# Second half of a hybrid decoder layer: V before K and Q, K's moves on ScalarE's queue, and part of the fixed copies on ScalarE

## The diff under test

In the second half the V blocks come before K and Q. The norm of the first half's last output block is cut into quarters, which VectorE does between its reads of the first four V blocks. ScalarE writes the X tile's fixed parts (masks, meta keys, meta values) in both halves, in a step `fixed` and in `carry`. ScalarE's queue moves K in the second half, and in the first half the meta keys arrive with the others and are copied. The values part of the X tile is done in its own step, earlier. A turn of the embedded rows comes after the product y of its step. The output product waits for each merged block by itself. A bank is now taken as the least recently used of its pool. The diff, cut to its core:

```diff
@@ -78,16 +81,23 @@
 
+    def use(self, b):
+        self.clock += 1
+        self.used[b] = self.clock
+
     def z(self, key, tile=None):
-        self.zc += 1
-        self.bank[key] = self.zpool[self.zc % len(self.zpool)]
+        b = min(self.zpool, key=lambda i: self.used[i])
+        self.use(b)
+        self.bank[key] = b
         if tile is not None:
...
         self.sc += 1
-        self.bank[key] = 3 + self.sc % 3
+        b = 3 + self.sc % 3
+        self.use(b)
+        self.bank[key] = b
 
@@ -103,11 +113,13 @@
     def move(self, key):
-        self.number("move", key)
+        if key[1] == "q":
+            self.number("move", key)
         self.add("move", key)
...
         self.number("rope", key)
+        self.ropes.append(key)
         self.add("rope", key)
@@ -278,8 +290,6 @@
                     self.add("x_again", (ps, "e", 1))
-                if 11 <= s <= 18:
-                    self.add("emb_turn", s - 11)
                 if 10 <= s <= 17:
@@ -287,6 +297,10 @@
                 self.add("wo", (ps, (s - w0) // 4, (s - w0) % 4))
+
+        def turn(step):
+            if ps == 0 and 13 <= step <= 20:
+                self.add("emb_turn", step - 13)
 
@@ -335,27 +349,33 @@
             self.add("consts", 0)
+            self.add("fixed", 0)
             k_chunk(2)
             q_chunk(0, 0, 1)
+            self.add("values", 0)
             q_tiles(0, 1)
...
             self.add("carry", 0)
-            self.add("values", 0)
         else:
+            self.w((ps, "v"), wide=True)
+            self.add("tables", 1)
+            for b in range(9):
+                v_block(b)
+                if b < 4:
+                    self.add("norm", (0, 7, b))
+                if b == 4:
+                    self.add("stored", (0, 7))
+            self.add("fixed", 1)
+            self.add("values", 1)
             k_tiles()
-            self.add("tables", 1)
             k_chunk(0)
...
                 q_chunk(0, p, 1)
-            self.w((ps, "v"), wide=True)
-            for b in range(9):
-                v_block(b)
             self.add("carry", 1)
-            self.add("values", 1)
 
@@ -423,8 +443,10 @@
             y_tile(1, c)
+            turn(2 * c)
             side(2 * c + 1)
             y_tile(0, c)
+            turn(2 * c + 1)
 
@@ -668,6 +691,20 @@
             return [i for i, (a, n) in enumerate(CHUNKS_M[ps]) if a <= token + OFFS[ps] < a + n][0]
+
+        def move_keys(w, e, key):
+            ps = key[0]
+            sig, d = move_of(key), ab[plan.nth["rope", key] % 2]
+            cs, n = CHUNKS_M[ps][key[2]]
+            c1 = 128 + cs - OFFS[ps]
+            w.wait_ge(dve_rope, key + (5,))
+            if ps == 1:
+                w.wait_ge(pe_z, (0, "o", 7, 3))
+            for kh in range(4):
+                for a in range(2):
+                    for half in range(2):
+                        r0 = half * 64 + a * 32
+                        e.dma_start(out=KT[r0:r0 + 32, kh, c1:c1 + n], in_=d[kh * 32:kh * 32 + 32, a, 0:n]).then_inc(sig.sem, sig.step(key, 16))
 
@@ -740,9 +777,9 @@
                     wo = wo01[:, cg] if cg < 2 else wo23[ps][:, cg - 2]
-                    w.wait_ge(dve_y, (ps, "mx", 15, 1))
                     take(b)
                     for kc in range(16):
+                        w.wait_ge(dve_y, (ps, "mx", kc, tb // 4))
                         if kc % 4 == 0:
@@ -868,9 +907,30 @@
                     table("natural_log_exp_and_others")
+                elif kind == "move" and key[:2] == (1, "k"):
+                    move_keys(w, e, key)
+                elif kind == "fixed":
+                    if key == 0:
+                        w.wait_ge(dve_norm, (8, 2))
+                    else:
+                        for tb in range(5, 8):
+                            w.wait_ge(y_out[tb % 3], (0, tb))
+                        w.wait_ge(dve_o, (0, 7, 3))
+                    w.wait_ge(c_in["cstb"], 0)
+                    e.activation(out=MKX[:].rearrange("p a b c -> p (a b) c"), in_=mask_x.unsqueeze(1).broadcast_to([128, 32, 128]), func=AF.Identity).then_inc(
+                        act_const.sem, act_const.step(("masks", key)))
+                    w.wait_ge(dve_v, (0, "vm"))
+                    vm = VM[:].unsqueeze(1)
+                    e.activation(out=VX[0][0:64], in_=vm[0:64].broadcast_to([64, 8, 4, 64]), func=AF.Identity).then_inc(
+                        act_const.sem, act_const.step(("meta values", key, 0)))
+                    e.activation(out=VX[1][64:128], in_=vm[64:128].broadcast_to([64, 8, 4, 64]), func=AF.Identity).then_inc(
+                        act_const.sem, act_const.step(("meta values", key, 1)))
                 elif kind == "carry":
+                    w.wait_ge(dve_carry, "meta keys")
+                    e.activation(out=KX[:, :, :, 64:128], in_=KM[:].unsqueeze(2).broadcast_to([128, 4, 8, 64]), func=AF.Identity).then_inc(
+                        act_const.sem, act_const.step(("meta keys", key)))
                     w.wait_ge(c_in["sink"], 0)
-                    w.wait_ge(dve_carry, ("masks", key))
+                    w.wait_ge(act_const, ("masks", key))
                     for j in range(2):
@@ -1003,6 +1063,16 @@
 
+            def normalise(ps, tb, h, nh):
+                m, c0, c1 = smean[tb % 2], D * h // nh, D * (h + 1) // nh
+                v = ry[tb % 3][:, c0:c1]
+                w.wait_ge(dve_o, (ps, tb, "rstd"))
+                e.scalar_tensor_tensor(out=v, in0=v, scalar=m[:, 0:1], in1=LG[:, c0:c1], op0=ALU.subtract, op1=ALU.mult).then_inc(
+                    dve_o.sem, dve_o.step((ps, tb, h, "c")))
+                w.wait_ge(dve_o, (ps, tb, h, "c"))
+                e.scalar_tensor_tensor(out=v, in0=v, scalar=m[:, 3:4], in1=LB[:, c0:c1], op0=ALU.mult, op1=ALU.add).then_inc(
+                    dve_o.sem, dve_o.step((ps, tb, h)))
+
             for kind, *rest in plan.steps:
@@ -1086,15 +1156,13 @@
                     if ps == 0:
-                        w.wait_ge(move_of((0, "k", 2)), (0, "k", 2))
+                        for c in range(3):
+                            w.wait_ge(move_of((0, "k", c)), (0, "k", c))
                         w.wait_ge(dve_init, "init")
+                        e.tensor_copy(out=KM[:, :, 0:NMETA], in_=KT[:, :, 128 - NMETA:128]).then_inc(dve_carry.sem, dve_carry.step("meta keys"))
+                        w.wait_ge(dve_carry, "meta keys")
                         e.memset(KT[:, :, 0:128], 0.0).then_inc(dve_carry.sem, dve_carry.step("first keys"))
-                        e.memset(Vt[:, 0, :, :], 0.0)
-                        e.memset(Vt[0:64, 1, :, :], 0.0)
                         e.tensor_copy(out=KTP[:], in_=KT[:, :, NT:NT + 128])
-                        w.wait_ge(dve_v, (0, "v", 8))
-                        e.tensor_copy(out=VtP[:, 0, :, :], in_=Vt[:, 8, :, :])
-                        e.tensor_copy(out=VtP[0:64, 1, :, :], in_=Vt[0:64, 9, :, :])
                         w.wait_ge(act_const, "ln")
@@ -1103,28 +1171,32 @@
                         e.tensor_copy(out=KT[:, :, 0:128], in_=KTP[:]).then_inc(dve_carry.sem, dve_carry.step("last keys"))
-                        e.tensor_copy(out=Vt[:, 0, :, :], in_=VtP[:, 0, :, :])
-                        e.tensor_copy(out=Vt[0:64, 1, :, :], in_=VtP[0:64, 1, :, :])
                     if ps == 1:
...
                             w.wait_ge(y_out[tb % 3], (0, tb))
-                        w.wait_ge(dve_o, (0, 7, 0))
+                        w.wait_ge(dve_o, (0, 7, 3))
                         for c in range(2):
...
                     w.wait_ge(dve_carry, ("last keys", "first keys")[1 - ps])
-                    e.tensor_copy(out=KX[:, :, :, 64:128], in_=KM[:].unsqueeze(2).broadcast_to([128, 4, 8, 64]))
                     e.tensor_copy(out=KX[:, :, :, 0:64], in_=KT[:, :, 128:128 + NT].rearrange("p a (b c) -> p a b c", b=8)[:, :, :, 64:128])
...
                         dve_carry.sem, dve_carry.step(("keys", ps)))
-                    w.wait_ge(c_in["cstb"], 0)
-                    e.tensor_copy(out=MKX[:].rearrange("p a b c -> p (a b) c"), in_=mask_x.unsqueeze(1).broadcast_to([128, 32, 128])).then_inc(
-                        dve_carry.sem, dve_carry.step(("masks", ps)))
                 elif kind == "values":
                     w.wait_ge(dve_v, (key, "v", 8))
-                    w.wait_ge(dve_carry, ("masks", key))
-                    vm = VM[:].unsqueeze(1)
-                    e.tensor_copy(out=VX[0][0:64], in_=vm[0:64].broadcast_to([64, 8, 4, 64]))
-                    e.tensor_copy(out=VX[1][64:128], in_=vm[64:128].broadcast_to([64, 8, 4, 64]))
+                    if key == 0:
+                        e.memset(Vt[:, 0, :, :], 0.0)
+                        e.memset(Vt[0:64, 1, :, :], 0.0).then_inc(dve_carry.sem, dve_carry.step(("first values", 0)))
+                        e.tensor_copy(out=VtP[:, 0, :, :], in_=Vt[:, 8, :, :])
```

(79 more changed lines are left out.)

1 line of the change is left out of this document (removed).

## The program it belongs to

```python
h = layer_norm(concat([meta, x]), ln_emb_g, ln_emb_b)
z = h @ w_in + b_in
xr, gr, q, k, v, ga, mg = split(z)
y_a = (rg_lru(causal_depthwise_conv(xr, conv_w, conv_b), ...) * silu(gr)) @ w_rnn_out
q, k = rope(q, pos), rope(k, pos)
o = sliding_window_sink_attention(q, k, v, sinks)
y_b = (o * silu(ga)) @ w_attn_out
g = sigmoid(mg)
out = (g[:, :2048] * y_a + g[:, 2048:] * y_b) @ w_o + b_o
h = layer_norm(alpha * h + out, ln_g, ln_b)
```

## Baseline

| | before |
|---|---|
| time, median of 3 runs | 2391.55 us (2389.67 to 2391.88) |
| the profiled execution: its time | 2390.71 us |
| its span, slowest core (all: 2379.7 to 2389.2) | 2389.2 us |
| TensorE busy | 2279.5 us, 95% |
| VectorE busy | 1329.1 us, 56% |
| ScalarE busy | 806.7 us, 34% |
| TensorE's share of the chain that ended last | 87% |
| mean granted clock of TensorE, core 0 | 0.984 |

### One profiled run, no edit

The page is one execution under the profiler, slowest core; times in us unless marked ns, Lnnn a source line. Parts: engine busy times, 40 slices in busy tenths (PEclk is TensorE's granted clock), DMA queues, the critical chain, the costliest instruction groups (busy, mean ns, idle before and its releaser), DMA issues.

```text
span 2389.2 us, 32636 instructions; the slowest of 8 cores (2379.7 to 2389.2 us)
## 1 busy us (share of the span) xinstructions
PE 2279.5 (95%) x11680; PEld 1080.6 (45%) x11680; DVE 1329.1 (56%) x1742; ACT 806.7 (34%) x1170; POOL 171.9 (7%) x317
## 2 busy tenths in 40 slices
PE   4999998999999999999998999989999999999998
PEld 4534444555544444444445444434444444444443
DVE  7565666688855365111685665678886441111167
ACT  3345466666621123110000646566554111000100
POOL 1000000000000000111000000000000000100100
PEclk9999999999999999999999999999999999999999
DMA  8343332344479977766874433334445895654573
GB/s 223 63 83 73 72 70 53 68 77 70 75 176 220 232 165 134 122 111 118 242 201 90 86 70 69 63 62 75 72 79 106 216 233 97 115 90 78 87 222 124
DMA packets 93506, 279.65 MB, mean 117 GB/s; under 512 B 29332, under 2 KB 40340, under 8 KB 80916
## 3 DMA queue, kind: packets, MB, share of 16 engines
q0 software_dynamic: 44928, 160.45, 40.1%
q1 hardware_dynamic: 48132, 116.59, 14.7%
q10 hardware_dynamic: 288, 0.52, 0.1%
HBM read 388.65 MB, written 37.75 MB: 178 GB/s over the span
## 4 chain that ended last, share of the span: by engine, by line
PE 87%; DVE 5%; issue 2%; ACT 2%; DMA 2%; SPq 1%; DVEq 0%; ACTq 0%; POOL 0%; POOLq 0%
PE ps L700 53%; PE ps L717 17%; PE ps L748 9%; PE ps L823 2%; PE ps L804 1%; DMA s_all<-x 1%; PE ps L808 1%; PE ps L729 1%; SPq L1428 1%; PE ps L780 1%; DVE s_all L1198 1%; ACT s_all L887 1%; DVE s_all L1075 1%; PE ps L787 0%; DVE s_all L999 0%
## 5 line engine op out<-in xcount | busy, mean ns | idle before, releaser
L700 PE MATMUL ps<-s_all 128*128 128x512 bf16 (+2 forms) x6560 | 1406.0, 374 | 34.3 <-DVE s_all L1075 31.5
L700 PEld LDWEIGHTS ps<-s_all 128*128 128x128 bf16 x6560 | 640.2, 99 | 764.5 <-issue 80.3
L717 PE MATMUL ps<-s_all 128*128 128x512 bf16 x2048 | 450.9, 381 | 0.0
L1252 DVE SCALAR_TENSOR_TENSOR s_all<-s_all,ps 128x512 f32<-128x512 f32 x128 | 87.5, 686 | 533.5 <-PE ps L717 532.8
L968 ACT ACTIVATE s_all<-ps,s_all 128x512 f32<-128x512 f32 x128 | 87.7, 687 | 712.7 <-PE ps L700 706.6
L717 PEld LDWEIGHTS ps<-s_all 128*128 128x128 bf16 x2048 | 201.0, 98 | 241.9 <-issue 4.0
L748 PE MATMUL ps<-s_all 128*128 128x512 bf16 x1024 | 221.3, 379 | 3.8 <-DVE s_all L1260 3.8
L1348 POOL DMA_DIRECT2D s_all<-w_in x196 | 106.7, 545 | 1486.1 <-PE ps L700 1441.5
L887 ACT ACTIVATE s_all<-ps 128x1024 bf16<-128x1024 f32 x128 | 123.7, 1018 | 191.7 <-PE ps L780 191.6
L748 PEld LDWEIGHTS ps<-s_all 128*128 128x128 bf16 x1024 | 100.0, 98 | 125.1 <-issue 4.8
L1198 DVE SCALAR_TENSOR_TENSOR s_all<-s_all 128x1040 f32<-128x1040 f32 (+1 forms) x96 | 124.1, 1293 | 10.3
(11 more groups left out here) (113 smaller groups left out, 1691.4 us busy)
## 6 DMA issues: line engine op xcount, KB each, us to landing
s_all<-w_in POOLq DMA_DIRECT2D x196, 512.0 KB, 5.1
s_all<-x SPq DMA_DIRECT2D x32, 1024.0 KB, 8.7
s_all<-w_attn_out POOLq DMA_DIRECT2D x32, 512.0 KB, 6.0
s_all<-w_rnn_out POOLq DMA_DIRECT2D x32, 512.0 KB, 6.4
r_s<-s_all SPq DMA_DIRECT2D x16, 1024.0 KB, 6.2
s_all<-w_o POOLq DMA_DIRECT2D x32, 512.0 KB, 9.4
s_all<-r_s SPq DMA_DIRECT2D x16, 1024.0 KB, 6.6
out<-s_all SPq DMA_DIRECT2D x15, 1024.0 KB, 4.3
```

Of the source, the lines that this page charges most:

```text
L700: mm = e.matmul(bank[:, 0:n], lhsT=wt[:, kc, :], rhs=HT[ps][:, kc, cs:cs + n], start=kc == 0, stop=kc == 15)
L717: mm = e.matmul(bank, lhsT=wt[:, kc, :], rhs=src[:, kc, 512 * h:512 * h + 512], start=kc == 0, stop=kc == 15)
L1252: e.scalar_tensor_tensor(out=d, in0=d, scalar=1.0, in1=BK[plan.bank[key]], op0=ALU.add, op1=ALU.mult).then_inc(dve_y.sem, dve_y.step(key))
```

## Timing with the edit

Run time went down by 1.1%.

The changed kernel takes 2364.31 us (median; 2361.5 to 2365.96 in 4 runs), the kernel before 2391.72 us beside it: 27.4 us less, a ratio of 0.9887 with a 95% interval of 0.9868 to 0.9906. The profiled execution took 2365.96 us, its cores 2352.4 to 2364.4 us.

The account below looks back on a forecast made before the run. TensorE, busy 2279.5 of 2389.2 us, was taken to bound the kernel, so only its idle or slow-restart stretches could pay. Gains of 10.6 + 7 + 7, about 24 us, less a small deduction for new waits, gave 2369 us (2359 to 2382).

Parts of the forecast that it names:

- Turns and finer waits: Before the embedded rows' turns (6.8 us) and the output product (3.8 us), TensorE's waits for VectorE go: all 10.6 us off.
- the rival in which VectorE's wait for the later turn comes back as a wait elsewhere: Slower side: VectorE's wait for the delayed turns costs another 15 us; with late K, near 2400 us; chance of slower 0.05.
- The start: First half: VectorE's block of fixed copies holds up a bank; about half leaves or comes earlier; up to 7.8 us, counted 7.
- The turn of the halves: Between the halves, 10.6 us of idling and slow matmuls; V first covers table loads and last norm; gain about 7 us.
- The remainder: At the turn of the halves, 2 to 4 us of waiting for Q's rotation stay, as K's moves still follow its rotation.
- The rival in which K comes too late and TensorE waits some 15 us: Second half: K starts 16 us later, VectorE stands still, TensorE restarts slowly; with delayed turns, near 2400 us; slower 0.05.
- the deduction: Over the whole kernel, a small amount taken off the sum of about 24 us for new waits, giving 2369 us.

## Review

### Why the prediction was right, and where its terms were off

The prediction was 2369 us (2359 to 2382), faster; measured were 2364.31 us. Its reading was that TensorE bounds the kernel and that only its idle stretches, with the slow matmuls behind them, can be won. That held: busy TensorE went from 2279.5 to 2272.2 us, while the span fell by 24.8 us in the profiled executions.

- **The main cause is not one part but three removals of waits of TensorE for VectorE**, of 7 to 10 us each: the products y of the first half fell from 444.9 to 435.4 us (median core), the start up to the first scores from 141.9 to 134.3, and the turn of the halves (from the first half's last output product to the second half's first scores) from 81.2 to 73.8. The largest is the later turn of the embedded rows: put alone into the kernel before, it brought the time from 2390.15 to 2380.93 us.
- **Turns and finer waits: 10.6 us forecast; the right mechanism.** The turns gave 7.4 us in the median core (10.8 in the two that also had restarts at the lower clock, 8.51 us for 32 matmuls instead of 7.07), the finer waits of the output product 2.1 us in each half, 11.6 us in all. The forecast left out the slow restarts. It held against the rival in which VectorE's wait for the later turn comes back as a wait elsewhere: with the later turns alone the stage of the products y took 437.5 us on all cores, and the output stage behind it lost at most 1.7 us, on three cores, to a slow restart behind a wait that was there before.
- **The start: 7 us forecast, 7.6 measured.** The step was that VectorE's block of copies ahead of attention holds a PSUM bank that TensorE needs, and that about half of the block goes. The block fell from 7.5 to 2.6 us, and the wait of 4.94 us with it. With the fixed parts put back on VectorE, the block lasted 5.7 us, TensorE waited 3.02 us at the same place, and 3.8 of the 7.6 us came back. The rest was not parted.
- **The turn of the halves: 7 us forecast, 7.4 measured, but one named cause was wrong and one was missing, so that the sum fits is partly luck.** The forecast had V first cover the norm and the tables, and K's moves apart from Q's on ScalarE's queue. With V put last again the stretch took 79.7 us instead of 73.8: that part is shown. With K put back on SyncE's queue it took 72.9 us: the separate queue is worth nothing, since 32 issues take 20.4 to 21.6 us on either, and VectorE waits for their landing. The forecast did not name the bank order, which removes the wait of 1.1 to 2.0 us in front of the first product: with V first and banks in rotation V's first block waited 1.0 to 4.0 us on all cores, with V last and the least recently used bank K's first products waited 0.3 us on one core and not at all on seven.
- **The remainder was somewhat smaller than forecast**: 2 to 4 us of waiting were expected to stay at the turn, and 0.9 to 3.2 us stayed (under 2.5 on seven cores), behind the landing of K's moves (VectorE held for 7.63 us on core 0, 10.96 before). The forecast named Q's rotation for it, and it is Q's rotation that is held, by K's buffer. The rival in which K comes too late and TensorE waits some 15 us did not come.
- **Left out of the sum**: 2.1 us won in the second half's attention, and 0.9 us lost (median; up to 4.1 on one core) to a new wait of the output product for its weights. The first is mostly the clock: it fell four times in this stretch on seven of the 8 cores before and three times on all after. On core 5 the same wait, 2.33 us before and 1.99 after, was followed by 16 matmuls in 5.30 us before and in 3.61 us after. Why the clock fell in one and not in the other is open; in the runs that put one part back it fell two to four times here, so this gain cannot be put down to a part of the change. The second appears with the full change, where the output product starts some 17 us earlier (1101.1 us instead of 1117.9, median core), and not with the later turns alone; what delays that load was not settled.

The timeline of TensorE of core 5 for that attention wait, before and after:

```profile
1372.48 5.30 PE L700 MATMUL ps<-s_all 128*128 128x512 bf16 x16 [2.33 <-DVE s_all L1075]
```

```profile
1351.46 3.61 PE L737 MATMUL ps<-s_all 128*128 128x512 bf16 x16 [1.99 <-DVE s_all L1145]
```

The forecast took 2.1 us off its gains for new waits (24.6 us less the 22.5 us from 2391.55, the kernel before without its disturbed run, to 2369); 2.3 us were lost in the median core, 0.9 to the wait for the weights and 1.4 in stretches of which the cause is open. Of the 4.7 us by which the time came out lower, the stretches show 3.9: 2.1 in attention, 1.0 in the turns and finer waits, 0.6 at the start and 0.4 at the turn of the halves, less 0.2 by the deduction.

### What to carry to other kernels

Where the bounding engine waits for an engine that is only 56% busy, as TensorE for VectorE here, look at what stands just before the awaited instruction in that engine's order: a block of copies or a whole-row norm of 3 to 7 us in front of a bank's reader costs the same as a slow engine. Move such blocks to an idle engine, cut them between the readers, or put work first whose readers are short. Where a pool of banks changes its size, take the bank that has been free longest; and before giving small transfers a second queue, check what the next step waits for: here Q's transfers were not ready to use a second queue, because Q's rotation waited for K's buffer.

### What the runs showed of the hardware

- A short wait may cost twice. Of like waits of 1.94 us in the kernel before, some were followed by 32 matmuls in 7.07 us and some in 8.5 us, on some cores and not on others; 16 matmuls took 5.30 us after a wait of 2.33 us and 3.61 us after one of 1.99. The granted clock shows it: behind the same 1.94 us it was 0.50 from 878.9 to 882.2 us on core 0 and 1.00 there on core 1, which are the two levels 1.2 and 2.4 GHz. The Trainium skill, page "TensorE: Matmul & The Clock Gate", section "What's actually happening", states these two levels and that idleness lowers the clock; core 0 here agrees, and core 1 shows that such a wait need not lower it.
- A transfer of 32 partitions within the on-chip memory takes 0.6 to 0.7 us to issue, on SyncE and on ScalarE (20.36 and 21.60 us for 32), and a second queue did not shorten the turn (72.9 against 73.8 us). The Trainium skill, page "DMA: Bandwidth & Descriptors", section "Issuing engines are not separate DMA queues", says that several issuing engines save only the time to initiate a transfer. The trace does not contradict it, but hardly tests it: eight of Q's transfers ran beside K's, and the rest waited for Q's rotation.
